# LayerNorms in two token halves, and feed-forward weights loaded into space that is already free

**Profile.** The page is one execution under the profiler, slowest core; times in us unless marked ns, Lnnn a source line. Parts: engine busy times, 40 slices in busy tenths (PEclk is TensorE's granted clock), DMA queues, the critical chain, the costliest instruction groups (busy, mean ns, idle before and its releaser), DMA issues.

```text
span 1481.9 us, 22623 instructions
## 1 busy us (share of the span) xinstructions
PE 1403.4 (95%) x8491; PEld 1280.9 (86%) x8491; DVE 1111.9 (75%) x1546; ACT 891.9 (60%) x1599; POOL 305.8 (21%) x295
## 2 busy tenths in 40 slices
PE   7999999999799999989999999997999999999995
PEld 7899999888699999878999998885888888888883
DVE  6888776778745345388887767787899889889884
ACT  5678776632543334356687866424687677777772
POOL 0058686001000000100486860011200000000001
PEclk9999999999999999999999999997999999999997
DMA  7332234422555355233322344225898899899870
GB/s 273 114 115 86 86 101 133 151 78 93 171 154 174 114 156 175 94 118 114 114 86 76 114 130 155 77 90 209 309 391 331 293 393 355 281 370 368 298 297 37
DMA packets 59066, 269.45 MB, mean 182 GB/s; under 512 B 9232, under 2 KB 9872, under 8 KB 50128
## 3 DMA queue, kind: packets, MB, share of 16 engines
q1 hardware_dynamic: 57552, 263.08, 50.2%
q0 software_dynamic: 1408, 4.99, 0.9%
HBM read 258.18 MB, written 9.86 MB: 181 GB/s over the span
## 4 chain that ended last, share of the span: by engine, by line
PE 77%; DVE 15%; issue 3%; ACT 3%; DMA 1%; DVEq 0%; POOL 0%; ACTq 0%; POOLq 0%
PE ps L1115 13%; PE ps L1117 13%; PE ps L1116 12%; PE ps L1466 7%; PE ps L1468 7%; PE ps L1467 7%; DVE Wl L1996 2%; PE ps L1295 2%; PE ps L1211 1%; DVE ml L2135 1%; PE ps L1288 1%; PE ps L1354 1%; PE ps L1338 1%; DVE kT L1652 1%; PE ps L1483 1%
## 5 line engine op out<-in xcount | busy, mean ns | idle before, releaser
L1115 PE MATMUL ps<-Xh,Wl 128*128 128x320 f32 x964 | 322.4, 334 | 22.6 <-DVE Wl L1991 7.8
L2135 DVE TENSOR_TENSOR ml<-mraw,mh 128x1408 fp32r<-128x1408 f32 (+1 forms) x216 | 307.7, 1457 | 34.9 <-ACT mh L996 33.5
L996 ACT ACTIVATE mh<-mraw 128x1408 fp32r<-128x1408 f32 (+1 forms) x216 | 267.6, 1254 | 103.6 <-PE ps L1468 73.3
L620 POOL TENSOR_TENSOR cacc<-cacc,G 128x320 f32<-128x320 f32 x240 | 257.8, 1074 | 238.7 <-ACT G L768 206.9
L1116 PE MATMUL ps<-Xl,Wh 128*128 128x320 f32 x964 | 300.4, 312 | 0.0
L1117 PE MATMUL ps<-Xh,Wh 128*128 128x320 f32 x964 | 300.3, 312 | 0.0
L1115 PEld LDWEIGHTS ps<-Xh,Wl 128*128 128x128 f32 x964 | 183.8, 191 | 30.8 <-DVE Wl L1996 9.3
L1996 DVE TENSOR_TENSOR Wl<-raw,Wh 128x1024 fp32r<-128x1024 f32 x137 | 185.0, 1353 | 12.1 <-ACT Wh L697 11.3
L1116 PEld LDWEIGHTS ps<-Xl,Wh 128*128 128x128 f32 x964 | 184.1, 191 | 3.2
L1117 PEld LDWEIGHTS ps<-Xh,Wh 128*128 128x128 f32 x964 | 183.3, 190 | 0.0
L697 ACT ACTIVATE Wh<-raw 128x1024 fp32r<-128x1024 f32 x137 | 143.6, 1050 | 33.3 <-PE ps L1117 29.1
(11 more groups left out here) (377 smaller groups left out, 2824.8 us busy)
## 6 DMA issues: line engine op xcount, KB each, us to landing
mraw<-w_moe SPq DMA_DIRECT2D x128, 704.0 KB, 8.3
raw<-w_mix SPq DMA_DIRECT2D x67, 1024.0 KB, 4.9
mraw<-w_moe SPq DMA_DIRECT2D x88, 512.0 KB, 4.7
fraw<-w_ffn SPq DMA_DIRECT2D x44, 512.0 KB, 3.6
fraw<-w_ffn SPq DMA_DIRECT2D x16, 704.0 KB, 4.1
Ss<-st_delta SPq DMA_DIRECT2D x2, 2048.0 KB, 9.7
o_delta_s<-Ss SPq DMA_DIRECT2D x8, 512.0 KB, 2.8
raw<-w_mix SPq DMA_DIRECT2D x4, 512.0 KB, 5.0
```

The source lines that it names most:

```text
L620: pool.tensor_tensor(cacc[:, i, :], cacc[:, i, :], G[:, 20 + n % 4, :], ALU.add).then_inc(tap_added, 1)
L996: act.activation(mh[:, n % MS, 0:w], mraw[:, n % MRAW, 0:w], ACT.Copy).then_inc(m_hi, 1)
L1115: pe.matmul(out, wl, xh, start=start, stop=False)
L2135: dve.tensor_tensor(ml[:, n % MS, 0:w], mraw[:, n % MRAW, 0:w], mh[:, n % MS, 0:w].bitcast(f32), ALU.subtract).then_inc(m_lo, 1)
```

**Old kernel.**

- time, median of 3 (lowest, highest): 1485.1 us (1484.15, 1485.35)
- the profiled execution's own time, its span: 1483.62 us, 1481.9 us
- busy share PE / PEld / DVE / ACT / POOL: 95% / 86% / 75% / 60% / 21%
- granted TensorE clock, mean: 0.981 of full speed
- chain that ended last: PE 77%, DVE 15%, issue 3%, ACT 3%, DMA 1%
- PE idle before the first matmuls after ln1 and ln2 of layer 0 (waits view, Xl L1775): 10.0 us in 2 waits

**Computes.**

```python
def trunk(x, ...):
    for l in range(DEPTH):                      # DEPTH = 2
        m, ... = token_mixers(x, ...)           # pooling, conv and gated-delta branches, then @ w_out
        x = layer_norm(DEEPNORM_ALPHA * x + m, ln1_g[l], ln1_b[l])
        if l % 2 == 0:
            f = swiglu(x, ffn_wg[j], ffn_wu[j], ffn_wd[j])           # dense, D_FF = 2816
        else:
            f = moe_swiglu(x, w_router[j], b_router[j], ...)         # top 2 of 8 experts
        x = layer_norm(DEEPNORM_ALPHA * x + f, ln2_g[l], ln2_b[l])

def layer_norm(x, g, b):
    mu = jnp.mean(x, -1, keepdims=True)
    var = jnp.mean(jnp.square(x - mu), -1, keepdims=True)
    return (x - mu) * lax.rsqrt(var + LN_EPS) * g + b
```

**Change tried.**

- ln1 and ln2 centre, square, sum the squares, take the root and the reciprocal, scale, and make Xh and Xl for tokens 0 to 159 (A) and then for tokens 160 to 319 (B). The halves have semaphores of their own, and the sums of squares a bank each.
- The first two units after ln1 of layer 0 and after ln2 of layer 0, and the router's product, run over A and then over B, with the same weights.
- The sum over channels takes tiles 0 to 6 from GpSimd and tile 7 by a second matmul.
- The buffers of raw feed-forward and expert weights move to space that the gates G held; five loads are issued once the mixed tiles are split, and no longer after all stores of the layer. `fhead(0, 0)`, `fhead(0, 1)`, `frest(0, 0)`, `frest(0, 1)` and, in ln2, the first `wrest` come earlier.

```diff
             # VectorE
             def ln(l, w):
+                if w == 2:
+                    wrest((l + 1) * NU)
                 dve.wait_ge(ln_sum, 2 * l + w)
+                total = ln_banks(l, w)[0]
...
                 for m in range(k):
-                    dve.scalar_tensor_tensor(out=src[:, m, :], in0=PS[6][:, 0:T], scalar=-1.0 / (128 * k), in1=src[:, m, :],
-                                             op0=ALU.mult, op1=ALU.add).then_inc(ln_cent, 1)
+                    centred(m, HALF_A).then_inc(a_cent, 1)
+                for m in range(k):
+                    centred(m, HALF_B).then_inc(ln_cent, 1)
+                if (l, w) == (0, 1):
+                    dve.wait_ge(out_done, (l + 1) * NOUT * 16)
+                    frest(0, 1)
                 if w == 2:
-                    wrest((l + 1) * NU)
                     wrest((l + 1) * NU + 1)
...
-                link(dve.reciprocal(rstd[:, :], std[:, :]))
+                link(dve.reciprocal(rstd[:, HALF_A], std[:, HALF_A]))
+                for m in range(k):
+                    scaled(m, HALF_A, a_norm)
+                    if m and routed:
+                        shifted(m - 1, HALF_A, a_norm, a0, a_aff)
+                    elif m and not last:
+                        rest(m - 1, HALF_A, a_hi, a0 + m, a_lo)
...
+                link(dve.reciprocal(rstd[:, HALF_B], std[:, HALF_B]))
+                for m in range(k):
+                    scaled(m, HALF_B, ln_norm)
...
             # ScalarE
             def ln(l, w):
                 for m in range(k):
+                    act.wait_ge(a_cent, a0 + m + 1)
+                    act.activation(sqx[:, m, HALF_A], src[:, m, HALF_A], ACT.Square).then_inc(a_sq, 1)
+                for m in range(k):
+                    if m == 2:
+                        act.wait_ge(a_sqs, a0 + k)
+                        act.activation(std[:, HALF_A], squares_a[:, HALF_A], ACT.Sqrt, scale=1.0 / (128 * k), bias=eps).then_inc(a_std, 1)
                     act.wait_ge(ln_cent, n0 + m + 1)
-                    act.activation(sqx[:, m, :], src[:, m, :], ACT.Square).then_inc(ln_sq, 1)
+                    act.activation(sqx[:, m, HALF_B], src[:, m, HALF_B], ACT.Square).then_inc(ln_sq, 1)
                 act.wait_ge(ln_sqs, sqs_at(l, w) + k)
-                act.activation(std[:, :], PS[7][:, 0:T], ACT.Sqrt, ...).then_inc(ln_std, 1)
+                act.activation(std[:, HALF_B], squares[:, HALF_B], ACT.Sqrt, scale=1.0 / (128 * k), bias=eps).then_inc(ln_std, 1)
...
                 for m in range(k):
+                    act.wait_ge(a_norm, a0 + m + 1)
+                    act.activation(Xh[:, m, HALF_A], X[:, m, HALF_A], ACT.Identity, bias=...).then_inc(a_hi, 1)
+                for m in range(k):
                     act.wait_ge(ln_norm, n0 + m + 1)
-                    act.activation(Xh[:, m, :], X[:, m, :], ACT.Identity, ...)
+                    act.activation(Xh[:, m, HALF_B], X[:, m, HALF_B], ACT.Identity, bias=...)
...
             # TensorE: the sum over channels
-                pe.matmul(PS[6][:, 0:T], ones(), rstd[:, :], start=True, stop=True).then_inc(ln_sum, 1)
+                pe.matmul(total[:, 0:T], ones(), rstd[:, :], start=True, stop=False)
...
+                pe.matmul(total[:, 0:T], ones(), last, start=False, stop=True).then_inc(ln_sum, 1)
...
             # TensorE: the first two units of the dense feed-forward
-                            for k0 in range(0, KT, 2):
-                                for j in range(2):
+                            for cut in (HALF_A, HALF_B):
+                                for k0 in range(0, KT, 2):
+                                    for j in range(2):
...
-                                        ins = mm3(PS[j][:, 0:T], fh[:, j, c], fl[:, j, c], xh[:, k, :], xl[:, k, :],
+                                            ins = mm3(PS[j][:, cut], fh[:, j, c], fl[:, j, c], xh[:, k, cut], xl[:, k, cut],
...
             # SyncE
+                sp.wait_ge(split_lo, split(l, "m", 7))
+                for n in range(5):
+                    load_ffn(n) if l == 0 else load_moe(n)
                 sp.wait_ge(*read(l, 1, "s1"))
...
                 sp.wait_ge(out_done, (l + 1) * NOUT * 16)
-                sp.wait_ge(split_lo, split(l, "m", 7))
```

More of the change, by code:

```diff
@@ L357, in ln_at, with a_at, ln_banks @@
             return l * sum(LNT) + sum(LNT[:w])
+        HALF_A, HALF_B = slice(0, T // 2), slice(T // 2, T)
+        def a_at(l, w):
+            return 8 * (2 * l + w - 1)
         def shifts(l, w):
             return 16 * l + 8 * (w - 1)
+        def ln_banks(l, w):
+            return [gbank(l, FIRST[U_WO + i]) for i in (5, 6, 4)] if w == 1 else [PS[6], PS[7], PS[5]]
         def router_next(l, w):
@@ L485, in build @@
             STEPS += ([("vblk", i // 2)] if i % 2 == 0 else []) + whole(U_WO + i) + [("delta", (2, f"s{i // 2}{i % 2}"))]
+            STEPS += [("first", 0)] if i == 6 else []
         STEPS += [("ln", 1)]
@@ L506, in load_block, with load_ffn, load_moe @@
                 sp.dma_start(raw[:, n % 3, 0:w, :], io["w_mix"][l, :, 2 * b:2 * b + w, :]).then_inc(raw_in[n % 3], 16)
+            def load_ffn(n):
+                e, i = divmod(n, FU)
+                k = KT if i < 2 * FT else FT
+                o = i * UNIT if i < 2 * FT else 2 * FT * UNIT + (i - 2 * FT) * FUNIT
+                sp.dma_start(fraw[:, i % 5, 0:k * 128], io["w_ffn"][e, :, o:o + k * 128]).then_inc(fraw_in[i % 5], 16)
+            def load_moe(n):
+                e, i = divmod(n, MN)
+                o = min(i, MG + MU) * FUNIT + max(i - MG - MU, 0) * D
+                sp.dma_start(mraw[:, n % MRAW, 0:mwidth(i)], io["w_moe"][e, :, o:o + mwidth(i)]).then_inc(m_raw[n % MRAW], 16)
             def load_experts(l):
@@ L576, in _ @@
                 sp.wait_ge(out_done, (l + 1) * NOUT * 16)
-                sp.wait_ge(split_lo, split(l, "m", 7))
                 if l == 0:
-                    load_experts(l)
+                    for n in range(5, 2 * FU):
+                        sp.wait_ge(f_lo, n + 1)
+                        load_ffn(n)
                 else:
-                    for n in range(MT):
+                    for n in range(5, MT):
                         if n >= MRAW:
                             sp.wait_ge(*m_rest(n - MRAW))
[L585 to L588, removed]
+                        load_moe(n)
                     with sp.If(overflow(sp)):
@@ L600, in sums @@
             def sums(ready, n0, done, d0):
-                for m in range(1, KT):
+                for m in range(1, KT - 1):
                     pool.wait_ge(ready, n0 + m + 1)
@@ L607, in sums @@
                         .then_inc(done, 1)
-                pool.wait_ge(done, d0 + KT - 1)
+                pool.wait_ge(done, d0 + KT - 2)
             def tap(l, i, k):
@@ L653, in _ @@
                         tap(l, *x)
-                    elif kind == "unit" and x > U_WO:
+                    elif kind == "unit" and U_WO < x < U_WO + 7:
                         m = x - U_WO
@@ L972, in ffn @@
                     fhead(lo, 1)
+                act.wait_ge(out_done, (l + 1) * NOUT * 16)
                 with act.Fori(lo, hi - 1) as e:
@@ L1092, in _ @@
                         exps(l, x)
+                    elif (kind, l) == ("first", 0):
+                        fhead(0, 0)
+                        fhead(0, 1)
                     elif kind == "rms":
@@ L1117, in mm3, with half @@
                 return pe.matmul(out, wh, xh, start=False, stop=stop)
+            def half(l, u, k0, cut):
+                n = l * NU + u
+                for k in (k0, k0 + 1):
+                    if cut == HALF_A:
+                        pe.wait_ge(a_lo, a_at(l - 1, 2) + k + 1)
+                    else:
+                        pe.wait_ge(split_lo, x_split(l) - KT + k + 1)
+                    c = slice(128 * k, 128 * k + 128)
+                    ins = mm3(gbank(l, FIRST[u])[:, cut], Wh[:, n % 3, c], Wl[:, n % 3, c], Xh[:, k, cut], Xl[:, k, cut],
+                              k == 0, k == KT - 1)
+                return ins
             def part(l, u, p):
@@ L1123, in part @@
                 hi, lo = Wh[:, n % 3, :], Wl[:, n % 3, :]
+                if l and u < 2:
+                    if p == 0:
+                        pe.wait_ge(w_lo, n + 1)
+                        bank_free(pe, l, g)
+                    half(l, u, 2 * p, HALF_A)
+                    if (u, p) == (1, 3):
+                        for k0 in range(0, KT, 2):
+                            for v in range(2):
+                                ins = half(l, v, k0, HALF_B)
+                                if k0 == KT - 2:
+                                    ins.then_inc(unit_done, 1)
+                    return
                 if n == 0 and p == 0:
@@ L1171, in eight @@
             def eight(at, bank, x_ready, made):
+                if at != WAB:
+                    for k in range(KT):
+                        pe.wait_ge(a_aff, k + 1)
```

(90 more changed lines are left out.)

95 lines of the change are left out of this document (39 added, 56 removed).

**Outcome.** The kernel needs nearly the same time, 0.26% more.

The changed kernel took 1488.58 us, median of 12 executions (1486.0 to 1492.56), beside 1484.62 us for the kernel before (median of 12, 1483.08 to 1487.48): a ratio of 1.0026, with a 95% interval of 1.0014 to 1.0038. Measured once more, again beside the kernel before, it took 1490.66 us for 1483.29 us, a ratio of 1.0043 (1.0026 to 1.0060). The change costs 4 to 7 us. The profiled execution took 1488.08 us, its span is 1486.3 us, and the mean granted TensorE clock in it is 0.986 of full speed. So this execution is slower than the profiled one of before at a clock that was, on the whole, higher (0.981 there).

A forecast was written before the change was run, and what follows sets the result against it. TensorE was taken to bound the kernel overall, but VectorE's last work to set most LayerNorm terms; gains of 2.1 + 0.1 + 1.5 + 1.2 = 4.9 us gave 1480.2 us, range 1476.5 to 1484.3.

The forecast's parts named there:

- the list of places where the sum was taken: The four LayerNorms, ln1 and ln2 of layers 0 and 1; earlier loads were said to remove no wait.
- ln1, layer 0: First LayerNorm of layer 0: earlier sum, filled root wait and weight splits off the chain, less instruction cost: 2.1 us gained.
- The fixed time: Cost of splitting on VectorE: about 0.1 us per extra instruction, some 2.4 us in a LayerNorm with 24 more.
- ln2, layer 0: Second LayerNorm of layer 0: third unit waits for VectorE's low part; instruction cost eats the overlap, leaving 0.1 us gained.
- ln1, layer 1, and the router: First LayerNorm of layer 1: the router waits for VectorE's last shift; 1.5 us gained.
- ln2, layer 1: Second LayerNorm of layer 1: ScalarE's last shifts end it, and A's shifts start early; 1.2 us gained.
- The gain itself: Whole kernel: the four LayerNorm gains together, 4.9 us; faster by over 0.2% was given 0.67.
- The way to the other side: Four LayerNorms: half instructions on VectorE and ScalarE cost 0.2 us each, adding 10 us, about 1490 us; slower by over 0.2%: 0.10.

**Why the prediction was wrong.**

The forecast was 1480.2 us, 4.9 us faster; the changed kernel took 1488.58 us beside 1484.62 us. The main cause of the slowdown is that TensorE works on weight units in halves of 160 tokens, and in a loop that grew by it. With every weight unit whole again and the feed-forward loop written out, the halved LayerNorms and early loads kept, the kernel took 1483.53 us where the changed one took 1490.66 us and the kernel before 1483.29 us beside it. Of those 7.1 us the traces place 5.0 to 5.4 us in one spot at a full clock: the passage from the first to the second chunk of the dense feed-forward, 10.56 us before and 15.98 and 15.60 us after. That one experiment takes back the halves of both chunks, those of layer 1 and the loop together, so it doesn't part the other 2 us between them.

- **The step that failed** is the list of places where the sum was taken. It had four LayerNorms and nothing else. The branch of TensorE's `ffn` that runs two units in halves is inside the loop over the chunks, so it also runs at the second chunk, where all of Xh and Xl has been there for over 100 us and halves cannot start anything sooner. There 96 matmuls of 160 columns stand for 48 of 320: 10.75 us for 7.04 us, as the spacing falls only from 0.147 to 0.112 us. The forecast priced halves on VectorE and not on TensorE.
- **The loop's code** was in no step either. TensorE stood still for 1.50 us (1.12 us in a second trace) at the jump back, where before it ran through. With the loop written out that stretch was 1.74 us shorter; with nothing but passed waits added to the loop of the kernel before, it was 1.56 us longer and the code was fetched a second time.
- **ln1, layer 0:** forecast 2.1 us, measured 0.76 us. The chain was the right one (VectorE's low part of the third unit). The sum over channels, forecast to start 0.8 us sooner, was there for VectorE 0.5 us sooner, counted from the last X. The fixed time was too low: 2.4 us were forecast, and centring, reciprocals and the passes that make X and Xl grew by 3.9 us (3.27 to 3.79, 2.15 to 2.29 and, without the weight splits among them, some 7.6 to 10.8 us). In the passes a pair of half instructions takes 0.59 us where the whole pair took 0.93 us, 0.13 us for each extra instruction and not 0.1, and ScalarE's first and last Xh of each half are waited for. The forecast's own two durations, 0.48 us for 256 columns and 0.28 us for 64, make a line with a fixed part of 0.21 us, so its 0.1 us was low by them too. TensorE's early start, 4.1 us sooner than before, was worth nothing: with those units whole the stretch took the same 33.25 us.
- **ln2, layer 0:** forecast 0.1 us, and the time of the third unit's low part that it named did come 0.3 us sooner than before. But that compares with a trace in which the clock was low while TensorE summed the squares. Beside whole LayerNorms at a full clock (the kernel before with passed waits in its loop), halves are 1.4 us late there. The whole stretch took 47.23 us after and 48.73 us before, and 47.00 us in that kernel with waits, so a gain of 1.5 us is not shown. In the second trace of the changed kernel it took 53.75 us, with 23.9 us at 1.2 GHz. The forecast held that VectorE alone ends this stretch; at the half clock TensorE does, as half-width matmuls then start 0.21 us apart, 20 us in 96 of them.
- **ln1, layer 1, and the router:** forecast 1.5 us, measured 0.67 us, less 0.43 us that the router behind it took longer: 0.24 us.
- **ln2, layer 1:** forecast 1.2 us; from the last add to ScalarE's last shift it took 18.65 us for 19.67 us, 1.0 us less, of which 0.6 us is left at the kernel's end, as the span ended 3.23 us after the last shift and before 2.79 us. The chain was right here; half of the forecast gain reached the end.
- **The gain itself** did not come either: with the halved LayerNorms and no half-width unit the kernel was level with the kernel before (ratio 0.9998, 0.9984 to 1.0013). So without the two costs above the forecast gain of 4.9 us would have been missed too.
- **The way to the other side** that the forecast named, half instructions that cost 0.2 us each and add 10 us, gave about 1490 us, close to what was measured, but by luck: on VectorE an extra one costs 0.06 us in centring and 0.13 us in the passes, and the halved LayerNorms alone were level.

For the first pair of traces the stretches add up. The spans differ by 4.4 us: +5.42 at chunk 2, +2.37 among the experts (with 3.4 us at the half clock that the trace before has not), +0.43 at the router, -0.76, -1.50 and -0.67 at three LayerNorms, -0.59 in the tail, -0.30 in the rest.

What stays open is the share of the clock. It is not the main cause: the changed kernel took 1488.6 us in the three executions with mean clocks of 0.986 and 0.987, and the kernel before, beside it, 1480.6 to 1481.7 us in four with 0.984. But with only the second chunk whole again and the loop written out, chunk 2 took 10.56 us as before, and yet the kernel took 1488.99 us beside 1485.48 us (ratio 1.0006 to 1.0063). Spells of 20 us or more at 1.2 GHz after ln2 of layer 0 stand in three of the four traces of kernels with halved units both in chunk 1 and in layer 1, and in none of the other four, whose spells around there sum to 6.8 or 10.2 us. Each began 0.6 to 1.5 us after TensorE had waited 1.73 us for the LayerNorm, and ended 2.2 to 4.2 us after the last half-width matmul. With layer 1's units in halves and both chunks whole the spell was 6.8 us, began behind the last half-width matmul, and the time was level (1485.80 us for 1485.48). One trace each doesn't settle what calls the spell, nor whether the half-width matmuls hold it. A dip of 3.4 us among the experts came in both traces of the changed kernel, at 1260.4 and 1265.8 us, and in no other. It began behind a wait of TensorE for VectorE's `Pm` and 12 matmuls of 2 columns; that wait was 1.01 and 0.92 us there and 0.40 to 0.62 us in the other six traces. What made it longer was not tried.

**What to carry to other kernels.**

Splitting a matmul along its columns so that it can start earlier pays only where TensorE's start is on the path, and it has a price at every place that the code runs: list the loop iterations and branches that share the code, and look up the spacing of short matmuls in a trace: here half the columns saved a quarter of the time. A finer split of a LayerNorm is bounded by what VectorE and ScalarE must still do for the last part; count the passes behind the last reduction, not the time of the first result. Before a wait is booked as a gain, look at the clock of the stage that it waits for: the wait for the root at ln2 was 2.26 us or 0.59 us in the same LayerNorm. When code in a hardware loop grows, look for a gap at the jump back and for new packets on the instruction queue.

**What the runs showed of the hardware.**

- Matmuls of 160 columns, each with a weight load of 128 columns, start 0.112 us apart at the full clock and 0.21 us apart at the half clock; those of 320 columns 0.147 and 0.27 us. Those of 2 columns are no closer than 0.11 us. Half the columns saved a quarter of the time.
- A loop on TensorE can run its second pass without any instruction fetch, or fetch all of it again: 1640 instructions did either, depending on the kernel around the loop, and the second way left TensorE idle for 1.12 to 1.50 us at the jump and made the passage 1.56 to 1.74 us longer.
- The granted clock fell to 1.2 GHz 0.6 to 1.5 us after TensorE had come back from a wait of 1.73 us, and stayed there for 20.5 and 23.9 us with TensorE busy all the time, until 2.2 to 4.2 us after the last of the half-width matmuls. In another trace of the same kernel the same wait had no such spell behind it. The stretch took 47.2 us without the spell and 53.8 us with it.
- A LayerNorm's sum of squares, 16 matmuls of 320 columns, took 4.57 us, and 6.25 us with 3.4 us at the half clock; VectorE's wait behind it grew from 0.59 to 2.26 us.
